# Chunked scan on eight cores: PE's addition to the running state moved ahead of the products inside the chunk

## The chip, the cores and the metric

The kernel runs on the eight NeuronCores of one Trainium2 chip. Each core works on its own 1280 tokens and exchanges nothing with the others. The metric is the device time of one execution in microseconds (us), that of the slowest core; smaller is better. Engines are named as in the profile: PE (TensorE, matrix products), PEld (its weight loads), DVE (VectorE), ACT (ScalarE), POOL (GpSimd) and SP (SyncE, which here only issues DMAs).

## The reference

One inference step of a trunk with four layers. Layers 0 and 2 mix tokens with a bidirectional Mamba-2 scan, layers 1 and 3 with a Fourier mixer; each is followed by a squared-ReLU MLP, with norms and modulation around both. The change lies in the scan, which goes over chunks of 128 tokens, per direction:

```python
    decay = jnp.exp(jnp.where(mask, seg, -jnp.inf))
    CB = jnp.einsum("bclgn,bcsgn->bclsg", Cc, Bc)
    y_diag = jnp.einsum("bclsg,bclsgr,bcsgr,bcsgrp->bclgrp", CB, decay, dtc, xc)
    decay_to_end = jnp.exp(cs[:, :, -1:] - cs)
    states = jnp.einsum("bclgn,bclgr,bclgrp->bcgrpn", Bc, decay_to_end * dtc, xc)
    chunk_decay = jnp.exp(cs[:, :, -1])

    def step(h, inp):
        s, d = inp
        return h * d[..., None, None] + s, h
...
    y_off = jnp.einsum("bclgn,bcgrpn,bclgr->bclgrp", Cc, h_starts, jnp.exp(cs))
    y = (y_diag + y_off).reshape(b, L, H, P)
```

`y_diag` are the products inside the chunk, `y_off` the product with the state before the chunk, and `h * d + s` the running state: decayed, then a chunk's share added. In the mixer the outputs of both directions and a skip term are summed, gated by SiLU(z), normed and projected.

## The kernel before, in words

Every engine has a program written out by hand, in one order, and engines wait for each other by counting semaphores alone. Each core has ten chunks. The heads come in four groups of eight, so the scan of a layer has 40 steps: step `y` is chunk `y % 10` of group `y // 10`. Direction 0 (forward) takes the chunks upwards. Direction 1 (backward) takes them downwards and runs ten steps ahead with its state, so that a step has the states of both directions for the same chunk. Its first ten additions, and two of direction 0, are made before the loop.

Step `y` on PE (lines 827 to 846) has two halves of four heads each. A half consists of these pieces, by function:

- `seg` (line 750), once per direction: the **mask products**, six matmuls that write the exponents of the decay matrix into PSUM; the last two have 512 columns.
- `y_before` (line 789): the product of C with the state before the chunk, one direction in each half, for step `y + 1`.
- `y_within` (line 767): the **products inside the chunk**, twelve matmuls with 64 weight columns (four heads: the skip diagonal and both directions). They wait for `mt`, the mix.
- `state_add` (line 730): the **addition to the state**, one matmul of 512 columns that adds a chunk's share onto the state kept in PSUM (`HB`, in the profile `pm`). The first half adds to direction 1 (chunk of step `y + 10`), the second to direction 0 (step `y + 2`). It waits for `xw`, POOL's weighed input, and for `kc`, the decay of the state on DVE; in the first chunk of a new sequence it starts the state afresh, and then waits not for `kc` but for `ho`.
- The second half ends with `gated_squares` (line 812, in three of ten steps: sums of squares for the norm) and `y_close` (line 802), which adds the product with the state to the step's output.

What the other engines do for it, each in its own order:

- ACT: `decay` (line 1080) takes exp of the mask exponents (`lt`, profile line L1087); `state_start` (line 1056) copies the state to SBUF before it changes (`hbf`, L879); `state_keep` (line 1044) copies out every second state for the result (`ho`, L879); `gated_squares` (L1102), at the end of the step after the one squared. For each half the decays stand first and the copy of the state behind them.
- DVE: in a step, in this order, `state_decay` of direction 1 (line 1340, multiplies the state in PSUM by its decay, `kc`), `gate`, `scale_before`, `mix` of the second half (line 1362, decay matrix times CB, 128x1024 bf16), `state_decay` of direction 0, `scale_before`, and `mix` of the next step's first half. So each state decay stands directly behind a mix. In the profile a mix is the DVE row 128x1024 bf16<-128x1024 bf16, a state decay the row pm<-pm 128x512 f32, or pm<-arena where the state has been loaded from DRAM to SBUF.
- POOL: `weigh` (line 382, profile line L386) multiplies x by its weight for the addition two chunks later. It has two buffers for each direction, so it waits for `hb`, the addition that frees one.

The waits stand in PE's program ahead of the first matmul of a piece, so what is written behind it comes later. In the first half of a step that order is:

```python
                    seg(4 * y + 3)
                    y_within(2 * y)
                    if y < 30:
                        state_add(1, y + 10)
```

Of the kernel before, what the change touches and what calls it, by code (L numbers as in the profile page):

```python
# [50 lines left out]
def emit(before, now):  # L51
# [25 lines left out]
    with contextlib.ExitStack() as st:  # L77
# [3 lines left out]
        def tick(name, *event, by=1):  # L81
            total[name] = total.get(name, 0) + by
            now[(name,) + event] = total[name]
            return by

        def at(name, *event):
            return before.get((name,) + event, 1)
# [131 lines left out]
        for s in range(50):  # L219
# [3 lines left out]
            if s >= 9 and (s - 9) < 40 and (s - 9) % 10 != 9:  # L223
                y = s - 9
# [19 lines left out]
        def chunk_of(d, n):  # L244

            return n % 10 if d == 0 else NCH - 1 - n % 10

        def fresh(d, n):

            return chunk_of(d, n) == (8, 9)[d]  # L250
# [203 lines left out]
        def pe_program(pe):  # L454
            tile = [0]

            def mm(out, lhsT, rhs, start, stop):
                return pe.matmul(out, lhsT, rhs, start=start, stop=stop, skip_group_check=True)  # L458
# [134 lines left out]
            def ssd(i):  # L593
# [136 lines left out]
                def state_add(d, n):  # L730
                    pe.wait_ge(S["xw"], at("xw", j, d, n))
                    if not fresh(d, n):
                        pe.wait_ge(S["kc"], at("kc", j, d, n))
                    elif n:
                        pe.wait_ge(S["ho"], at("ho", j, d, n - 1))
                    mm(HB[d], B_tm[n // 10][:, chunk_of(d, n), :], xwt[d][n % 2], fresh(d, n), False).then_inc(
                        S["hb"], tick("hb", j, d, n))
# [12 lines left out]
                def seg(u):  # L750
                    v, d = u // 2, u % 2
                    y, hq = v // 2, v % 2
                    g, c = y // 10, y % 10
                    jj0 = d * 32 + g * 8 + hq * 4
                    ck = slice(c * 128, (c + 1) * 128)
                    if u >= 2:
                        pe.wait_ge(S["lt"], at("lt", j, u - 2))
                    else:
                        pe.wait_ge(S["sz"], at("sz", j, 14))
                    for hh in range(4):  # L760
                        mm(SEG[d][:, hh * 128:(hh + 1) * 128], ecol[:, jj0 + hh:jj0 + hh + 1].to_broadcast([128, 128]),
                           cshlT[:, ck], hh == 0, False)
                    mm(SEG[d].rearrange("p (h l) -> p h l", h=4), nuhlT[:, ck],
                       ecol[:, jj0:jj0 + 4].unsqueeze(2).to_broadcast([128, 4, 128]), False, False)
                    mm(SEG[d], ident, negm[d], False, True).then_inc(S["seg"], tick("seg", j, u))

                def y_within(v):

                    y, hq = v // 2, v % 2
                    g, c = y // 10, y % 10  # L770
                    if hq == 0:
                        if y >= 2:
                            pe.wait_ge(S["yg"], at("yg", j, y - 2))
                        if c == 0:
                            pe.wait_ge(S["dg"], at("dg", j, g))
                        elif y == 1:
                            pe.wait_ge(S["sz"], at("sz", j, 15))
                    pe.wait_ge(S["mt"], at("mt", j, v))
                    for hh in range(4):
                        hl = hq * 4 + hh  # L780
                        p0 = (hl % 2) * 64
                        out = YB[y % 2][p0:p0 + 64, (hl // 2) * 128:(hl // 2 + 1) * 128]
                        xh = x_tm[g][:, c, hl * 64:(hl + 1) * 64]
                        mm(out, xh, diagD[g % 2][:, hl, :], hl < 2, False)
                        for d in range(2):
                            ins = mm(out, xh, MT[v % 2][:, d * 512 + hh * 128:d * 512 + (hh + 1) * 128], False, False)
                    ins.then_inc(S["ydone"], tick("ydone", j, v))

                def y_before(y, d):

                    if (y, d) not in befores:
                        return
                    g, c, n = y // 10, y % 10, step_of(d, y)
                    pe.wait_ge(S["hbf"], at("hbf", j, d, n))
                    if (y, d) in before_prev:
                        pe.wait_ge(S["yo"], at("yo", j, *before_prev[y, d]))
                    else:
                        pe.wait_ge(S["sz"], at("sz", j, 15))
                    mm(OB, CgT[g][:, c * 128:(c + 1) * 128], hst[hslot[d, n][0]], True, True).then_inc(
                        S["ob"], tick("ob", j, y, d))  # L800

                def y_close(y):
                    for d in range(2):
                        if (y, d) not in befores:
                            continue
                        pe.wait_ge(S["yo"], at("yo", j, y, d))
                        for t in range(4):
                            ins = mm(YB[y % 2][:, t * 128:(t + 1) * 128], yo[d][y % 2][:, t * 128:(t + 1) * 128], ident,
                                     False, True)
                    ins.then_inc(S["Y"], tick("Y", j, y))  # L810

                def gated_squares(y):

                    part = token_part(y % 10)
                    if part is None:
                        return
                    n = RANGES[part][1] - RANGES[part][0]
                    for h in range(2):
                        pe.wait_ge(S["sqg"], at("sqg", j, y, h))
                        for t in range(2):  # L820
                            ins = mm(PQ[32 * part:32 * part + 32, 0:n], ones_b[:, 0:32], sqg[h][:, t, 0:n], False, False)
                        ins.then_inc(S["sqg_mm"], tick("sqg_mm", j, y, h))
# [6 lines left out]
                for y in range(40):  # L829
                    seg(4 * y + 2)  # L830
                    if y < 39:
                        y_before(y + 1, 0)
                    seg(4 * y + 3)
                    y_within(2 * y)
                    if y < 30:
                        state_add(1, y + 10)
                    if y < 39:
                        seg(4 * y + 4)
                        y_before(y + 1, 1)
                        seg(4 * y + 5)  # L840
                    y_within(2 * y + 1)
                    if y >= 2:
                        gated_squares(y - 2)
                    if y < 38:
                        state_add(0, y + 2)
                    y_close(y)
                gated_squares(39)

# [745 lines left out]
```

## Time and profile before

| what | value |
|---|---|
| median of 3 runs | 2781.54 us (2778.97 to 2781.78) |
| the profiled execution | 2779.62 us |
| its span, slowest core (core 1) | 2778.1 us |
| spans of the eight cores | 2764.8 to 2778.1 us |
| PE busy | 2460.3 us, 89% of the span |
| DVE busy | 1070.2 us, 39% |
| ACT busy | 1003.3 us, 36% |
| POOL busy | 381.1 us, 14% |
| first scan, PE's first step to its last | some 324.6 to 543.5 us |
| second scan | some 1670.8 to 1891.3 us |

The profile is of the slowest core, all times from the start of its span. A row of the timeline shows instructions of one form that follow each other on an engine: start, length, engine, line, operation, how many, and in brackets how long the engine had been idle and who released it. All of PE's matmuls have line L458, since one helper records them. PE's matmuls are pipelined: a record is longer than the time until the next can start, so distances are read from start to start. The SBUF tensors are all parts of one, "arena", and the PSUM tensors are "pa" (the wide banks) and "pm" (the two states).

### The profile page before, as it was taken

The page shows a single profiled execution, that of the slowest core. Times are in us where ns is not written, and L with a number is a line of the kernel's source. Part 1 is how long each engine was busy: PE and PEld are TensorE (multiplying, and loading weights), DVE is VectorE, ACT ScalarE, POOL GpSimd, SP SyncE. Part 2 cuts the span into 40 slices and gives each one's busy share as a digit, 9 for nine tenths or more (in the row PEclk, how much of TensorE's full clock was granted, in tenths as well). Part 3 has the DMA queues.
Part 4 walks back from the last instruction along what each step waited for, and adds up shares of the span by engine and source line. Part 5 has one row for each costly group of instructions (what it writes and reads, how often), then busy time and mean ns, then how long its engine had stood idle before and what let it go on. Part 6 is the DMA issues. An engine that isn't in the chain of part 4 may idle for free.

```text
span 2778.1 us, 44629 instructions; the slowest of 8 cores (2764.8 to 2778.1 us)
## 1 busy us (share of the span) xinstructions
PE 2460.3 (89%) x17234; PEld 1331.5 (48%) x17234; DVE 1070.2 (39%) x1383; ACT 1003.3 (36%) x1275; POOL 381.1 (14%) x470
## 2 busy tenths in 40 slices
PE   1799899998999688999968989999799996979995
PEld 1455455553555333455535545555355542435552
DVE  0465487633320222331125727874332014143202
ACT  2466577504210313320045747771422014152101
POOL 1010455100110000011000034530011100000000
PEclk9999999998999899899989999999899998989998
DMA  8283322133665401467522323212266641023331
GB/s 181 47 139 67 80 78 74 62 57 66 118 113 97 106 1 31 86 113 140 116 54 46 54 51 102 74 59 59 44 122 114 115 88 41 16 38 61 61 61 76
DMA packets 66732, 215.87 MB, mean 78 GB/s; under 512 B 7520, under 2 KB 8928, under 8 KB 66528
## 3 DMA queue, kind: packets, MB, share of 16 engines
q0 software_dynamic: 42912, 151.28, 31.7%
q1 hardware_dynamic: 23616, 61.74, 6.5%
q8 instruction: 145, 2.38, 0.3%
q14 instruction: 59, 0.48, 0.1%
HBM read 332.78 MB, written 31.46 MB: 131 GB/s over the span
## 4 chain that ended last, share of the span: by engine, by line
PE 79%; ACT 8%; DVE 6%; issue 4%; DMA 3%; ACTq 0%; DVEq 0%; SPq 0%; POOL 0%; POOLq 0%
PE pa L458 74%; PE pm L458 5%; DVE arena L1147 3%; ACT arena L900 2%; ACT arena L889 2%; DMA arena<-xT 2%; DVE arena L1150 2%; ACT arena L1102 1%; DVE arena L1226 1%; DMA arena<-ssd_w_zx 1%; ACT arena L879 1%; ACT arena L894 0%; ACT arena L1087 0%; ACT arena L892 0%; DMA yT<-arena 0%
## 5 line engine op out<-in xcount | busy, mean ns | idle before, releaser
L458 PE MATMUL pa<-arena 128*128 128x512 bf16 (+4 forms) x14922 | 2336.7, 317 | 152.3 <-ACT arena L889 62.5
L458 PEld LDWEIGHTS pa<-arena 128*128 128x128 bf16 (+1 forms) x14922 | 1223.2, 100 | 1183.3 <-issue 333.3
L1150 DVE TENSOR_TENSOR arena<-arena 128x1024 bf16<-128x1024 bf16 (+4 forms) x408 | 342.7, 852 | 468.1 <-ACT arena L923 391.7
L1147 DVE SCALAR_TENSOR_TENSOR arena<-pa,arena 128x1279 f32<-128x1279 f32 (+2 forms) x160 | 202.3, 1281 | 540.7 <-PE pa L458 505.0
L458 PE MATMUL pm<-arena 128*128 128x2 bf16 (+3 forms) x2312 | 226.5, 218 | 140.9 <-ACT arena L900 36.6
L889 ACT ACTIVATE arena<-arena 128x1280 bf16<-128x1280 f32 x72 | 86.7, 1260 | 712.0 <-PE pa L458 683.8
L923 ACT ACTIVATE arena<-pa 128x1280 f32<-128x1280 f32 x128 | 158.4, 1237 | 412.6 <-PE pa L458 412.6
L386 POOL TENSOR_TENSOR arena<-arena 128x512 bf16<-128x512 bf16 x160 | 207.7, 1301 | 309.5 <-PE pm L458 286.6
L458 PEld LDWEIGHTS pm<-arena 128*128 128x128 bf16 x2312 | 125.9, 100 | 238.3 <-issue 198.4
L879 ACT ACTIVATE arena<-pm 128x512 bf16<-128x512 f32 (+3 forms) x354 | 203.2, 592 | 98.5 <-PE pm L458 96.9
L1147 DVE SCALAR_TENSOR_TENSOR arena<-arena 128x256 f32<-128x256 f32 (+3 forms) x210 | 173.9, 879 | 164.8 <-ACT arena L894 98.7
L1150 DVE TENSOR_TENSOR arena<-pa,arena 128x512 bf16<-128x512 f32 (+3 forms) x304 | 184.8, 620 | 131.6 <-PE pa L458 94.3
L1087 ACT ACTIVATE arena<-pa 128x512 bf16<-128x512 f32 x320 | 189.6, 599 | 124.2 <-PE pa L458 120.4
L366 POOL DMA_DIRECT2D arena<-ada_w x96 | 51.0, 532 | 863.1 <-PE pm L458 624.6
L366 POOL DMA_DIRECT2D arena<-mlp_w x128 | 68.0, 532 | 607.7 <-PE pa L458 556.3
L1150 DVE TENSOR_TENSOR pm<-pm,arena 128x512 f32<-128x512 f32 x128 | 89.0, 695 | 93.1 <-ACT arena L879 92.3
L900 ACT ACTIVATE arena<-arena 128x1024 bf16<-128x1024 f32 (+1 forms) x128 | 98.9, 820 | 24.5 <-DVE arena L1147 23.1
L1005 ACT ACTIVATE arena<-pa,arena 128x1280 f32<-128x1280 f32 x48 | 68.0, 1417 | 64.3 <-PE pa L458 64.3
L979 ACT ACTIVATE arena<-pa 128x1280 bf16<-128x1280 f32 x32 | 39.2, 1236 | 71.1 <-PE pa L458 71.0
L1018 ACT ACTIVATE arena<-arena 128x1280 bf16<-128x1280 f32 x48 | 60.4, 1259 | 5.3 <-DVE arena L1150 5.3
L1229 DVE CAST arena<-pa 128x1280 bf16<-128x1280 f32 x8 | 11.9, 1492 | 110.2 <-PE pa L458 110.2
L366 POOL DMA_DIRECT2D arena<-ssd_w_zx x32 | 17.0, 531 | 256.8 <-PE pa L458 185.4
(38 smaller groups left out, 268.1 us busy)
## 6 DMA issues: line engine op xcount, KB each, us to landing
arena<-mlp_w POOLq DMA_DIRECT2D x128, 512.0 KB, 7.1
arena<-ada_w POOLq DMA_DIRECT2D x96, 512.0 KB, 5.1
st_out<-arena SPq DMA_DIRECT2D x80, 256.0 KB, 2.1
arena<-ssd_w_zx POOLq DMA_DIRECT2D x32, 512.0 KB, 5.4
arena<-xT SPq DMA_DIRECT2D x16, 640.0 KB, 12.8
arena<-ssd_w_out POOLq DMA_DIRECT2D x16, 512.0 KB, 9.3
arena<-dftA SPq DMA_DIRECT2D x16, 512.0 KB, 7.5
x_spill<-arena SPq DMA_DIRECT2D x8, 640.0 KB, 8.1
```

Of the source, the lines that this page charges most:

```text
L366: pool.dma_start(out=slots[:, n % NSLOT, 0:src.shape[1]], in_=src).then_inc(S[w], tick(w, by=16))
L386: pool.tensor_tensor(out=h8(xwt[d][n % 2]), in0=h8(x_tm[g][:, c, :]), in1=perhead(wst, d, c, g), op=ALU.mult).then_inc(S["xw"], tick("xw", ...
L458: return pe.matmul(out, lhsT, rhs, start=start, stop=stop, skip_group_check=True)
L879: return act.activation(out=out, in_=in_, func=AF.Copy)
L889: act.activation(out=sqb[k % 2], in_=src[:, k, :], func=AF.Square).then_inc(S["sq"], tick("sq", q, k))
L900: ins = act.activation(out=hT[:, k, r0:r1], in_=tmpf[k % 2][:, r0:r1], func=AF.Identity, bias=mb[:, b_off + k, u:u + 1])
L923: act.activation(out=rt[ft % 2], in_=PA[ft % 2][:, 0:T], func=AF.Relu).then_inc(S["rt"], tick("rt", i, ft))
L1005: act.activation(out=cvb[t % 2], in_=PA[t % 2][:, 0:T], func=AF.Identity, bias=convb[:, ct:ct + 1], scale=convw[:, ct, 1:2]).then_inc(S["c ...
L1018: act.activation(out=out, in_=cvb[t % 2], func=AF.Silu).then_inc(S["cvs"], tick("cvs", j, t))
L1087: act.activation(out=LT[v % 2][:, d * 512:(d + 1) * 512], in_=SEG[d], func=AF.Exp).then_inc(S["lt"], tick("lt", j, u))
L1147: return dve.scalar_tensor_tensor(out=out, in0=in0, scalar=scalar, in1=in1, op0=op0, op1=op1)
L1150: return dve.tensor_tensor(out=out, in0=in0, in1=in1, op=op)
```

## The change

In each half of a step `state_add` stands ahead of `y_within`. In the first half they trade places; in the second half `state_add` passes `y_within` and `gated_squares`.

```diff
                     seg(4 * y + 3)
-                    y_within(2 * y)
                     if y < 30:
                         state_add(1, y + 10)
+                    y_within(2 * y)
                     if y < 39:
                         seg(4 * y + 4)
                         y_before(y + 1, 1)
                         seg(4 * y + 5)
+                    if y < 38:
+                        state_add(0, y + 2)
                     y_within(2 * y + 1)
                     if y >= 2:
                         gated_squares(y - 2)
-                    if y < 38:
-                        state_add(0, y + 2)
                     y_close(y)
```

The programs of ACT, DVE, POOL and SP are unchanged, instruction for instruction. On PE the second half of step 2 stood like this before. A row is one form of matmul with its outputs and the semaphores waited for; 128x128 and the 128x512 pair behind it are a `seg`, 64x128 is `y_within`, pm is `state_add`, and the rows that wait for s_yo are `y_close`.

```order
L458 MATMUL pa<-arena 128x128 [waits s_lt]
L458 MATMUL pa<-arena 128x128 x3
L458 MATMUL pa<-arena 128x512 x2
L458 MATMUL pa<-arena 64x128 [waits s_mt]
L458 MATMUL pa<-arena 64x128 x11
L458 MATMUL pm<-arena 128x512 [waits s_xw,s_kc]
L458 MATMUL pa<-arena 128x128 [waits s_yo]
```

Twelve products stood between the mask products and the wait for the state decay (s_kc). The same place in the changed kernel:

```order
L458 MATMUL pa<-arena 128x128 [waits s_lt]
L458 MATMUL pa<-arena 128x128 x3
L458 MATMUL pa<-arena 128x512 x2
L458 MATMUL pm<-arena 128x512 [waits s_xw,s_kc]
L458 MATMUL pa<-arena 64x128 [waits s_mt]
L458 MATMUL pa<-arena 64x128 x11
L458 MATMUL pa<-arena 128x128 [waits s_yo]
```

The wait for s_kc now comes directly behind the mask products, and the wait for the mix (s_mt) behind it. The second place is the second half of step 5, the first with sums of squares (the rows 32x512), before:

```order
L458 MATMUL pa<-arena 64x128 [waits s_mt]
L458 MATMUL pa<-arena 64x128 x11
L458 MATMUL pa<-arena 32x512 [waits s_sqg]
L458 MATMUL pa<-arena 32x512
L458 MATMUL pa<-arena 32x512 [waits s_sqg]
L458 MATMUL pa<-arena 32x512
L458 MATMUL pm<-arena 128x512 [waits s_xw,s_kc]
```

And in the changed kernel:

```order
L458 MATMUL pm<-arena 128x512 [waits s_xw,s_kc]
L458 MATMUL pa<-arena 64x128 [waits s_mt]
L458 MATMUL pa<-arena 64x128 x11
L458 MATMUL pa<-arena 32x512 [waits s_sqg]
L458 MATMUL pa<-arena 32x512
L458 MATMUL pa<-arena 32x512 [waits s_sqg]
L458 MATMUL pa<-arena 32x512
```

Here the addition has passed the four sums of squares as well.

## Rows read from the trace of the kernel before

**Rows 1.** The page: engine table, PE's part of it, and the chain by engine.

```profile
PE 2460.3 (89%) x17234; PEld 1331.5 (48%) x17234; DVE 1070.2 (39%) x1383; ACT 1003.3 (36%) x1275; POOL 381.1 (14%) x470
PE 79%; ACT 8%; DVE 6%; issue 4%; DMA 3%; ACTq 0%; DVEq 0%; SPq 0%; POOL 0%; POOLq 0%
```

**Rows 2.** Windows, both scans: length, busy us, PE's granted clock, DMA share, GB/s.

```profile
324.60:543.50 218.90, 208.70 (x2372) 124.48 (x2372) 167.19 (x249) 156.31 (x276) 93.48 (x67) 0.99 0.23 73
1670.80:1891.30 220.50, 210.30 (x2379) 125.40 (x2379) 168.13 (x250) 156.33 (x276) 92.71 (x67) 0.99 0.23 73
```

**Rows 3.** PE's waits, 324.6 to 543.5: us in total, times, longest.

```profile
PE pm L458 <- DVE pm L1150: 5.1, 8, 0.9
PE pa L458 <- DVE arena L1150: 4.2, 12, 2.3
```

**Rows 4.** Timeline of PE, step 7: last mask products, and an addition (pm).

```profile
365.47 0.56 PE L458 MATMUL pa<-arena 128*128 128x512 bf16 x3
...
367.78 0.38 PE L458 MATMUL pa<-arena 128*128 128x512 bf16 x1
...
368.55 0.39 PE L458 MATMUL pm<-arena 128*128 128x512 bf16 x1
...
370.53 0.38 PE L458 MATMUL pa<-arena 128*128 128x512 bf16 x1
```

**Rows 5.** Timeline, the other engines in the same step.

```profile
366.77 0.69 DVE L1150 TENSOR_TENSOR arena<-arena 128x1024 bf16<-128x1024 bf16 x1 [0.65 <-ACT arena L1087]
366.78 1.58 POOL L386 TENSOR_TENSOR arena<-arena 128x512 bf16<-128x512 bf16 x1 [0.96 <-PE pm L458]
367.38 0.69 DVE L1150 TENSOR_TENSOR pm<-pm,arena 128x512 f32<-128x512 f32 x1
...
368.31 0.60 ACT L1087 ACTIVATE arena<-pa 128x512 bf16<-128x512 f32 x1 [0.27 <-PE pa L458]
...
368.80 0.59 ACT L879 ACTIVATE arena<-pm 128x512 bf16<-128x512 f32 x1
...
369.09 1.59 POOL L386 TENSOR_TENSOR arena<-arena 128x512 bf16<-128x512 bf16 x1 [0.73 <-PE pm L458]
```

**Rows 6.** Timeline, step 8: mask product, decay of a loaded state, addition.

```profile
372.63 0.56 PE L458 MATMUL pa<-arena 128*128 128x512 bf16 x3
...
372.77 1.21 DVE L1150 TENSOR_TENSOR pm<-arena 128x512 f32<-128x512 f32 x1 [0.25 <-ACT arena L879]
...
374.13 0.38 PE L458 MATMUL pm<-arena 128*128 128x512 bf16 x1 [0.66 <-DVE pm L1150]
```

**Rows 7.** Timeline, step 5: a mix that starts while POOL weighs.

```profile
355.46 1.04 POOL L386 TENSOR_TENSOR arena<-arena 128x512 bf16<-128x512 bf16 x1 [2.08 <-PE pm L458]
355.90 1.16 DVE L1150 TENSOR_TENSOR arena<-arena 128x1024 bf16<-128x1024 bf16 x1
```

**Rows 8.** Timeline of PE, steps 5 and 9: additions behind ACT's long squares.

```profile
354.94 0.38 PE L458 MATMUL pm<-arena 128*128 128x512 bf16 x1 [0.86 <-DVE pm L1150]
...
377.08 0.38 PE L458 MATMUL pm<-arena 128*128 128x512 bf16 x1 [0.36 <-DVE pm L1150]
```

**Rows 9.** Timeline of PE: last mask product of the first half, steps 10 and 20.

```profile
382.53 0.55 PE L458 MATMUL pa<-arena 128*128 128x512 bf16 x2
...
438.18 0.55 PE L458 MATMUL pa<-arena 128*128 128x512 bf16 x2
```

**Rows 10.** Groups by line and form, PE, 382.5 to 438.2: sums of squares.

```profile
L458 PE MATMUL pa<-arena 128*32 128x512 bf16 x8 | 2.1, 382 | 0.0
```

**Rows 11.** Timeline of PE, step 32: last mask product, then the addition.

```profile
506.23 0.55 PE L458 MATMUL pa<-arena 128*128 128x512 bf16 x2
...
507.20 0.38 PE L458 MATMUL pm<-arena 128*128 128x512 bf16 x1
```

**Rows 12.** Windows at the first scan's opening, columns as in rows 2.

```profile
321.20:324.60 3.40, 1.03 (x7) 0.51 (x7) 1.99 (x3) 1.16 (x4) 0.00 (x0) 0.99 1.05 160
324.60:328.00 3.40, 3.35 (x24) 1.90 (x25) 1.33 (x2) 1.84 (x4) 0.01 (x1) 0.50 1.01 216
```

## The prediction
> **What bounds the kernel now.** I read the engine table first: PE is busy 89% of the span and carries 79% of the chain that ended last [rows 1]. Then the two scans, where alone the change acts: they fill 218.9 and 220.5 us of the span, and PE is busy 208.7 and 210.3 us in them [rows 2]. So PE bounds the scan too, nothing behind a scan hides a longer one (the output projection starts from its last step), and a wait of PE is paid in full. The list of PE's waits in the first scan shows few of them: 5.1 us, in 8 places, before an addition to the state, whose releaser is DVE's state decay, and 4.2 us for other DVE work [rows 3]. The question is what PE waits for when the addition stands one place earlier.
>
> The timeline of one quiet step gives the clockwork. I call S the start of the last mask product of a half; after it PE is free for the next thing 0.21 us later (the products are that far apart). The three S of the step stand at 365.47, 367.78 and 370.53: 2.31 us through a first half, 2.75 us through a second half with its closing, 5.06 us a step [rows 4]. In the old order the addition starts at 368.55, which is 0.77 after S, so the products inside the chunk take 0.56 of PE's time [rows 4]. From S = 365.47 the others follow: the mix starts at S+1.30 (366.77) and ends at S+1.99; the state decay behind it on DVE ends 0.61 after the mix (368.07); POOL's weighing starts at 366.78, and at 369.09 in the next half, 0.54 after the addition that frees its buffer [rows 5]. That state decay is the one that the next half's addition waits for.
>
> **The change part by part.** It adds and removes no instruction, no DMA and no semaphore; the rows of DVE, ACT, POOL and SP are the same ones. On PE each addition passes twelve products, in second halves also the gated squares' products where they occur. 30 additions of direction 1 and 38 of direction 0 move in each scan. Three things follow.
>
> *The addition meets a state decay that isn't ready.* PE may go on 0.15 us after the decay's end (373.98 to 374.13 in [rows 6]). For the second half that is 368.07 + 0.15 = 368.22, while PE is free at 367.78 + 0.21 = 367.99: a wait of 0.23 us. In the old order 0.56 us of products covered it. In a first half the interval ahead is 2.75 instead of 2.31, and the cover remains.
>
> *POOL now starts ahead of the mix.* In the old order POOL's weighing starts 0.01 us after the mix, and the mix keeps its 0.69 us while POOL needs 1.58 [rows 5]. The new addition of a first half stands at S+0.21, so POOL starts at S+0.75, 0.55 ahead of the mix. The trace has this case: POOL at 355.46 takes 1.04, and the mix that starts inside it takes 1.16 and ends 0.55 after POOL does [rows 7]. So the mix ends at 0.75 + 1.04 + 0.55 = S+2.34 instead of S+1.99, its state decay at S+2.95, and the second half's addition may start at S+3.10. PE is free for it at 2.31 + 0.21 = S+2.52. The wait is **0.58 us**. That delays the second half's POOL start to 0.21 + 0.58 + 0.54 = 1.33 after its own S, again just behind the mix at 1.30, so first halves stay covered.
> The Trainium skill (SBUF — State Buffer, section on two separate sides) has the port pair of DVE and GpSimd as a lock that the first one holds for its whole instruction while the other is fully blocked. By it the mix would end 0.69 after POOL, not 0.55, and each wait would be 0.14 us longer, some 7 us in all; the row's 0.55 goes into the sum, as it is this very pair.
>
> *Steps that aren't quiet,* per ten steps (one head group):
> - Eight second halves wait 0.58: 4.6 us.
> - The one whose state is read from SBUF has a slower decay: 1.21 us, and PE resumes at 374.13 where it is free at 372.63 + 0.21 = 372.84 [rows 6]. It waits 1.3 us. The one that starts a fresh state waits for no decay: 0.
> - ACT squares the gated output after three of ten steps. Where the squares are long, the state copy and decay behind them come late, and PE waited 0.86 and 0.36 us for two additions [rows 8]. Now those additions come 0.56 earlier, against a second half ahead of them that is 0.58 or 1.3 longer: 0.86 + 0.56 - 0.58 = 0.84, and for the other, whose old gap counts only from modelled ends, about 0.4.
> - Behind the fresh second half there is no wait, so POOL starts ahead of the mix there too; with 2.54 instead of 2.75 to the next S (one product with the state before is missing), its first half waits 3.10 - 2.75 = 0.35.
>
> New waits per ten steps: 4.6 + 1.3 + 0.84 + 0.4 + 0.35 = 7.5 us. What they replace: ten steps take 438.18 - 382.53 = 55.65 us [rows 9]. Without a wait they'd take ten times 5.06, less four pieces of 0.21 that two of the steps lack, plus 2.1 of products for the squares (eight of 512 columns, four of half of that, 0.21 each per 512) [rows 10]: 51.9. So 3.7 us are waits today, and **3.8 us** are added. The same relations, put to the old places, give back the old waits (1.3 - 0.56 = 0.74 at the loaded state, where the trace has 0.66), which is why I trust them.
>
> In the last ten steps no addition of direction 1 is left and POOL has nothing to start in a first half. In even steps the addition now starts at 507.20 where PE could take it at 506.23 + 0.21 [rows 11], 0.76 late, 0.56 of it covered. Uncovered: three even steps of 0.76, four odd ones of 0.23 + 0.21 (the missing product shortens the half) = 4.0, less three times the 0.2 that is there today: **3.4 us**.
>
> A scan gets 3 x 3.8 + 3.4 = 14.8 us longer, two scans 29.6. The profiled execution takes 2779.6 us (span 2778.1), so 2809.2; the median of the runs, 2781.5, stands 1.9 higher, and I write **2810 us**, 1.0% slower. Within 0.2%, or 5.6 us, a measurement couldn't tell it from no change.
>
> **The rivals.**
> 1. *POOL keeps behind the mix,* or the mix isn't slowed. Ordinary waits are then 0.23 (five odd steps) and 0.76 - 0.21 = 0.55 (three even ones): 2.8 per ten steps instead of 4.6, and no 0.35. The rest stays: 5.4 - 3.7 = 1.7 per ten steps, 8.5 a scan, **2797 us**. For it: only 0.01 us separated the two before. Against it: the weighing has waited for nothing but the addition. Chance 0.12.
> 2. *POOL wins in second halves too.* 1.33 against 1.30 is close. Then the mix ends at 1.33 + 1.04 + 0.55 = 2.92, the first half's addition may start at 2.92 + 0.61 + 0.15 = 3.68 against 2.75 + 0.58 + 0.21 = 3.54: 0.14 for some 24 halves, 3.4 a scan, **2817 us**. Chance 0.15, with the fuller lock above in the same place.
> 3. *The clock falls.* Before the first scan's opening PE was busy 1.03 of 3.4 us, and in the next 3.4 us the granted clock was 0.50, the lower of its two levels [rows 12]. If the two longest waits of each ten steps had that effect, 16 stretches would lose 1.7 us each: 27 us, **2836 us**. Against it: the scans hold their clock through today's waits of 0.86 (0.99 in [rows 2], which holds the opening). Chance 0.05. The Trainium skill (TensorE: Matmul & The Clock Gate, on a second failure mode) says that frequent short idles between groups of matmuls make the clock swing, which speaks for this rival.
> 4. *Not slower: the state chain was the bound.* An addition that lands 0.56 earlier lets ACT copy the state and DVE decay it earlier. If that set the waits of [rows 3], all 5.1 us would go in each scan: **2771 us**. It decides if ACT's copy starts when its state lands; the trace has it 0.49 behind the decay ahead of it on ACT (368.31, then 368.80), while the state that it copies was written in the first half of that step, ahead of 367.78 [rows 4, 5]. Chance 0.03; that gain and new waits cancel to within 5.6 us: 0.05.
>
> **How the numbers follow.** 0.60 is left for the forecast, 2803 to 2814 by a tenth of a microsecond either way in 0.58. The range takes in the first two rivals with those bounds, 2796 to 2822, and leaves out the clock and the cases that aren't slower. Faster by over 0.2%: 0.03; within: 0.05; slower: 0.60 + 0.12 + 0.15 + 0.05 = 0.92.
>
> **What would show it.** PE's waits for the state decay rise from 5.1 us in 8 places to some 25 us in about 35 in each scan; a quiet step takes 5.6 instead of 5.06 us; mixes of first halves take over 1 us and POOL's weighing there 1.04 instead of 1.58; the 55.65 us of ten steps become 59.4. It is wrong if quiet steps stay under 5.2 us, if the scans' clock falls below 0.97, or if time changes outside the scans.

## The result, and the profile after

The changed kernel takes 2814.5 us (median) where the kernel before takes 2780.7 us beside it: 1.0121 times as long, 95% interval 1.0101 to 1.0140. It is slower by some 34 us. One of the four executions of the changed kernel, at 2945.55 us, had one die at a lower clock, and like every such execution here it counts in no ratio. The profiled executions stand at 2815.25 and 2779.62 us.

The engine table and the chain by engine of the changed kernel, first; they answer to [rows 1]:

```profile
PE 2472.9 (88%) x17234; PEld 1329.7 (47%) x17234; DVE 1093.9 (39%) x1383; ACT 1003.8 (36%) x1275; POOL 366.2 (13%) x470
PE 77%; ACT 9%; DVE 7%; issue 4%; DMA 3%; ACTq 0%; DVEq 0%; SPq 0%; POOL 0%; POOLq 0%
```

PE has lost share of the chain to ACT and DVE, DVE is busy 24 us longer and POOL 15 us shorter, with the same instructions. To see where the time lies, the spans of both kernels were cut at the last mask product of the first half of step 0 and at the last closing of each scan. These are windows, with columns as in [rows 2], of the kernel before (core 1): first scan, between the scans, second scan, what follows.

```profile
325.88:543.52 217.64, 207.48 (x2367) 123.69 (x2365) 166.65 (x249) 155.80 (x275) 93.48 (x67) 0.99 0.22 72
543.52:1673.74 1130.22, 1020.43 (x6239) 540.50 (x6240) 361.28 (x432) 338.20 (x356) 97.18 (x166) 0.94 0.42 79
1673.74:1891.32 217.58, 207.38 (x2367) 123.83 (x2365) 166.89 (x249) 155.73 (x275) 92.71 (x67) 0.99 0.22 71
1891.32:2778.10 886.78, 792.64 (x4506) 410.20 (x4506) 241.33 (x237) 195.70 (x191) 50.16 (x95) 0.95 0.36 70
```

The same four windows of the changed kernel (core 3):

```profile
329.31:562.17 232.86, 211.97 (x2367) 122.07 (x2365) 179.49 (x249) 156.30 (x275) 85.43 (x67) 0.99 0.21 66
562.17:1691.39 1129.22, 1018.08 (x6240) 539.98 (x6240) 361.11 (x432) 337.84 (x356) 97.19 (x166) 0.94 0.42 79
1691.39:1923.94 232.55, 211.63 (x2367) 122.06 (x2365) 178.26 (x249) 156.23 (x275) 85.88 (x67) 0.99 0.20 65
1923.94:2813.70 889.76, 795.55 (x4506) 410.80 (x4506) 241.07 (x237) 195.71 (x191) 50.17 (x95) 0.95 0.35 69
```

The scans got 15.2 and 15.0 us longer, 30.2 together, at the same granted clock (0.99). The rest of the difference of the spans, 35.6 us, is 3.4 us ahead of the first scan (329.31 on core 3 against 325.88 on core 1; the eight cores of the kernel before start their scan at 316.3 to 327.3), 1.0 us less between the scans, and 3.0 us more behind the second. Between the scans core 1 of the kernel before takes some 3 us more than its other seven cores; by the median of the eight cores the changed kernel is 1.6 us longer there, not shorter.

A quiet step of the changed kernel shows how a scan gets longer. This is the timeline of step 13: PE's last mask products (406.94, 409.25, and 412.56 of the next step), its additions (pm), and POOL, DVE and ACT beside them; it answers to [rows 4, 5].

```profile
406.94 0.38 PE L458 MATMUL pa<-arena 128*128 128x512 bf16 x1
407.15 0.38 PE L458 MATMUL pm<-arena 128*128 128x512 bf16 x1
...
407.68 1.04 POOL L386 TENSOR_TENSOR arena<-arena 128x512 bf16<-128x512 bf16 x1 [1.17 <-PE pm L458]
...
408.23 1.03 DVE L1150 TENSOR_TENSOR arena<-arena 128x1024 bf16<-128x1024 bf16 x1 [0.71 <-ACT arena L1087]
...
409.19 0.69 DVE L1150 TENSOR_TENSOR pm<-pm,arena 128x512 f32<-128x512 f32 x1
...
409.25 0.38 PE L458 MATMUL pa<-arena 128*128 128x512 bf16 x1
410.02 0.38 PE L458 MATMUL pm<-arena 128*128 128x512 bf16 x1 [0.40 <-DVE pm L1150]
...
410.54 0.69 DVE L1150 TENSOR_TENSOR arena<-arena 128x1024 bf16<-128x1024 bf16 x1
410.55 1.59 POOL L386 TENSOR_TENSOR arena<-arena 128x512 bf16<-128x512 bf16 x1 [1.83 <-PE pm L458]
...
412.56 0.38 PE L458 MATMUL pa<-arena 128*128 128x512 bf16 x1
```

The first half's addition starts 0.21 after S, POOL 0.74 after S, and the mix, which starts 1.30 after S as ever, meets it and takes 1.03 instead of 0.69 us. The state decay behind it ends at 409.88, the addition of the second half starts at 410.02, and PE could have taken it at 409.25 + 0.21 = 409.46: a wait of 0.56 us. The step takes 412.56 - 406.94 = 5.62 us, before 5.06 [rows 4]. The profile prints 0.40 for this wait, because it counts from the modelled end of the matmul ahead; the start-to-start distance is the full price.

PE's waits in the first scan of the changed kernel, as in [rows 3]:

```profile
PE pm L458 <- DVE pm L1150: 18.6, 41, 0.8
PE pa L458 <- DVE arena L1150: 2.3, 1, 2.3
```

The groups by line and form of the mix and of POOL's weighing there (count, busy us, mean ns, idle time before), of the kernel before and then of the changed one:

```profile
L1150 DVE TENSOR_TENSOR arena<-arena 128x1024 bf16<-128x1024 bf16 x79 | 60.5, 766 | 27.5 <-ACT arena L1087 27.0
...
L386 POOL TENSOR_TENSOR arena<-arena 128x512 bf16<-128x512 bf16 x64 | 87.6, 1369 | 111.1 <-PE pm L458 111.1
```

```profile
L1150 DVE TENSOR_TENSOR arena<-arena 128x1024 bf16<-128x1024 bf16 x79 | 73.3, 928 | 29.8 <-ACT arena L1087 27.2 <-PE pa L458 1.0
...
L386 POOL TENSOR_TENSOR arena<-arena 128x512 bf16<-128x512 bf16 x64 | 79.5, 1243 | 132.3 <-PE pm L458 132.3
```

41 waits for a state decay where there were 8; a mix takes 928 ns in the mean and took 766; POOL's weighing takes 1243 and took 1369. The last mask products of the first halves of steps 10 and 20, which answer to [rows 9]:

```profile
389.45 0.38 PE L458 MATMUL pa<-arena 128*128 128x512 bf16 x1
...
449.21 0.38 PE L458 MATMUL pa<-arena 128*128 128x512 bf16 x1
```

Ten steps take 59.76 us, before 55.65.

### The profile page after: what moved, and what is told of

It is laid out like the page before. It is cut to its first block, busy times and chain, and to the rows that moved or that the text cites. A ratio compares the mean times of both kernels' runs of the same rounds, so it can differ in the third digit from the quotient of the medians.

```text
span 2813.7 us, 44629 instructions; the slowest of 8 cores (2798.1 to 2813.7 us)
## 1 busy us (share of the span) xinstructions
PE 2472.9 (88%) x17234; PEld 1329.7 (47%) x17234; DVE 1093.9 (39%) x1383; ACT 1003.8 (36%) x1275; POOL 366.2 (13%) x470
## 3 DMA queue, kind: packets, MB, share of 16 engines
q8 instruction: 145, 2.38, 0.3%
## 4 chain that ended last, share of the span: by engine, by line
PE 77%; ACT 9%; DVE 7%; issue 4%; DMA 3%; ACTq 0%; DVEq 0%; SPq 0%; POOL 0%; POOLq 0%
PE pa L458 72%; PE pm L458 5%; DVE arena L1147 3%; ACT arena L900 2%; ACT arena L889 2%; DMA arena<-xT 2%; DVE pm L1150 2%; ACT arena L879 2%; DVE arena L1150 1%; DVE arena L1226 1%; DMA arena<-ssd_w_zx 1%; ACT arena L1102 1%; ACT arena L1087 1%; ACT arena L894 0%; ACT arena L892 0%
## 5 line engine op out<-in xcount | busy, mean ns | idle before, releaser
L1150 DVE TENSOR_TENSOR arena<-arena 128x1024 bf16<-128x1024 bf16 (+4 forms) x408 | 366.6, 911 | 471.8 <-ACT arena L923 390.3
L386 POOL TENSOR_TENSOR arena<-arena 128x512 bf16<-128x512 bf16 x160 | 192.8, 1208 | 350.0 <-PE pm L458 328.8
```

The lines of the kernel that those rows point to most:

```text
L386: pool.tensor_tensor(out=h8(xwt[d][n % 2]), in0=h8(x_tm[g][:, c, :]), in1=perhead(wst, d, c, g), op=ALU.mult).then_inc(S["xw"], tick("xw", ...
L1150: return dve.tensor_tensor(out=out, in0=in0, in1=in1, op=op)
```

## The experiments

The theory to be tested has two parts. An addition that stands ahead of the products meets a state decay that DVE makes only behind a mix; and POOL, which that addition sets free, starts ahead of the mix and lengthens it. Rivals: every earlier addition costs, whatever it waits for; the collision with POOL plays no part; PE's order costs by itself. The times below are ratios to the kernel before, run beside them on the same chip; e4 and e6 to e8 ran on another chip than e1, e2, e3 and e5, so kernels of the two groups are compared by these ratios.

| kernel | ratio | 95% interval | at 2780 us |
|---|---|---|---|
| the change | 1.0121 | 1.0101 to 1.0140 | 2814 |
| e1, first halves only | 1.0018 | 1.0009 to 1.0027 | 2785 |
| e2, second halves only | 1.0093 | 1.0078 to 1.0108 | 2806 |
| e3, the change, POOL behind the mix | 1.0063 | 1.0051 to 1.0075 | 2798 |
| e4, before, POOL behind the mix | 0.9983 | 0.9970 to 0.9997 | 2775 |
| e5, the change, decay ahead of the mix | 0.9988 | 0.9972 to 1.0003 | 2777 |
| e6, before, decay ahead of the mix | 1.0042 | 1.0026 to 1.0059 | 2792 |
| e7, e5 with the skip diagonal split | 0.9940 | 0.9917 to 0.9963 | 2763 |
| e8, e6 with POOL behind the mix | 0.9979 | 0.9967 to 0.9991 | 2774 |

**Each half alone.** e1 makes the first hunk of the change, e2 the second and third.

> Only the first half's addition (direction 1) stands ahead of the products inside the chunk; the second half is as before. Forecast's theory (an addition pays where its state decay isn't ready, and in first halves it is ready): quiet steps stay at 5.06 to 5.1 us, although the mixes of second halves now take 1.03 us, as POOL starts ahead of them; only the additions behind ACT's long squares wait 0.5 us more. 2783 to 2789 us. Rival (every addition that stands earlier costs, wherever it is): half of the change's 34 us, some 2798 us.

> Only the second half's addition (direction 0) stands ahead of the products and the squares; the first half is as before. Forecast's theory: the waits in second halves come, but POOL still starts behind the mix in first halves, so they are 0.23 us in odd and 0.55 us in even steps and not 0.56 in all: 2.8 us per ten steps instead of 4.6, 2802 to 2808 us. Rival (the collision with POOL plays no part): the second half alone gives nearly all of the change, 0.56 in every step, 2811 us or more. Rival (every addition costs alike): 2798 us.

e1 costs 5 us, e2 26 us: the halves aren't alike, as the theory wants and the rival doesn't. PE's waits for a state decay in the first scan, of e1 and then of e2:

```profile
PE pm L458 <- DVE pm L1150: 9.8, 10, 1.4
```

```profile
PE pm L458 <- DVE pm L1150: 14.2, 28, 1.1
```

In e1 there are ten waits, long ones behind ACT's squares (the longest 1.4 us, before 0.9), and quiet steps wait for nothing, although the mixes of their second halves are slow. In e2 there is a wait in nearly every second half. Its size, from the last mask products of step 13 in e2:

```profile
403.21 0.38 PE L458 MATMUL pa<-arena 128*128 128x512 bf16 x1
...
405.52 0.38 PE L458 MATMUL pa<-arena 128*128 128x512 bf16 x1
...
408.50 0.38 PE L458 MATMUL pa<-arena 128*128 128x512 bf16 x1
```

The second half takes 2.98 us where 2.75 is what it needs: 0.23 us of wait, not 0.56. With POOL behind the mix in first halves, the wait has only the size of the uncovered state decay. The rival in which POOL plays no part had 0.56 here. In even steps the wait is longer, as expected: the addition of step 12 starts at 400.68, where PE could take it at 400.14.

**POOL kept behind the mix.** One more wait in POOL's weighing, on the mix of the half whose addition frees the buffer; e3 puts it into the changed kernel, e4 into the one before.

```diff
                     if n >= 2:
                         pool.wait_ge(S["hb"], at("hb", j, d, n - 2))
+                    if n >= (4, 12)[d]:
+                        pool.wait_ge(S["mt"], at("mt", j, 2 * (n - 4) + 2 if d == 0 else 2 * (n - 12) + 1))
```

> The changed kernel, where POOL's weighing also waits for the mix of the half whose addition frees its buffer, so that it never starts ahead of that mix. Forecast's theory (0.35 of the 0.56 us in a second half is the mix that POOL holds up): the mixes take 0.69 us again, second halves wait 0.23 in odd and 0.55 in even steps, step 7's 0.33 us goes: about 2 us per ten steps, 2799 to 2804 us. Rival (the mix's length doesn't matter, the wait is set elsewhere): 2814 us as the change.

> The kernel before with nothing changed but POOL's weighing, which also waits for the mix of its half. Forecast's theory (slow mixes add to the old waits behind ACT's squares only): the 10 or so slow mixes of a scan become 0.69 us, 2772 to 2779 us. Rival (POOL's later end delays an addition, or the old waits have another cause): no change, 2780, or slower.

e3 gives back 16 of the change's 34 us, 1 us more than expected. The mix's group in its first scan:

```profile
L1152 DVE TENSOR_TENSOR arena<-arena 128x1024 bf16<-128x1024 bf16 x79 | 56.7, 717 | 33.9 <-ACT arena L1089 25.3 <-PE pa L460 8.2
```

The last mask products of step 13 in e3:

```profile
402.18 0.38 PE L460 MATMUL pa<-arena 128*128 128x512 bf16 x1
...
404.49 0.38 PE L460 MATMUL pa<-arena 128*128 128x512 bf16 x1
...
407.46 0.38 PE L460 MATMUL pa<-arena 128*128 128x512 bf16 x1
```

The mix takes 717 ns in the mean, and the second half 2.97 us: the wait of 0.56 us has become 0.22. So the collision is worth about 0.34 us of each wait in an odd step, and nearly half of the whole change. In the kernel before (e4) the same edit gains 0.17%, just clear of no change: there only 12 of the 79 mixes of the first scan were slow (over 0.75 us), and the wait leaves 3.

**The state decay ahead of the mix.** e5 is the changed kernel with ACT copying the state between the two decays of a half, and DVE decaying it ahead of the half's mix; e6 is the same reorder on the kernel before.

```diff
                 for y in range(40):
-                    if y < 30:
-                        state_start(1, y + 10)
-                    if y <= 30:
-                        state_keep(1, y + 9)
                     decay(4 * y + 2)
-                    decay(4 * y + 3)
                     if y < 38:
                         state_start(0, y + 2)
                     if y < 39:
                         state_keep(0, y + 1)
+                    decay(4 * y + 3)
+                    if y < 39:
                         decay(4 * y + 4)
+                        if y < 29:
+                            state_start(1, y + 11)
+                        if y < 30:
+                            state_keep(1, y + 10)
                         decay(4 * y + 5)
...
-                    mix(2 * y + 1)
                     if y < 38:
                         state_decay(0, y + 2)
+                    mix(2 * y + 1)
                     if y < 39:
                         scale_before(y + 1, 1)
+                        if y < 29:
+                            state_decay(1, y + 11)
                         mix(2 * y + 2)
```

(The state decay of direction 1 at the head of DVE's step goes, and the first uses of direction 1 stand ahead of the loops.)

> The changed kernel, where ACT copies the state between the two decays of a half and not behind both, and DVE decays the state ahead of the half's mix and not behind it. Forecast's theory (the cost is the wait for a state decay that stands behind the mix): quiet steps are back at 5.06 us with the addition still ahead of the products, and the additions behind ACT's squares wait less than before: 2755 to 2775 us. Rival (the place of the addition on PE costs by itself, by weight loads, the clock or POOL): quiet steps stay above 5.3 us, 2800 us or more.

> The kernel before, its additions at their old places, with the same reorder of ACT and DVE as in e5 (state copy between the two decays, state decay ahead of the mix). The mix then starts about 1.4 to 1.9 us after S, and POOL, which starts 1.31 after S as the addition is late, is ahead of it. Forecast's theory (POOL's start against the mix's start decides): the mix of a second half ends some 2.9 us after S, and the products inside the chunk, due at 2.52, wait about 0.5 us for it: quiet steps 5.5 to 5.6 us, 2785 to 2812 us, clearly slower than e5. Rival (only the state decay matters): no waits in quiet steps, within 4 us of e5's 2772.

e5 takes away what the change cost: 2777 us, 2 us above the range that was expected, and not to be told from the kernel before (the interval holds 1). Its last mask products of step 13:

```profile
397.94 0.38 PE L458 MATMUL pa<-arena 128*128 128x512 bf16 x1
...
400.25 0.38 PE L458 MATMUL pa<-arena 128*128 128x512 bf16 x1
...
403.00 0.38 PE L458 MATMUL pa<-arena 128*128 128x512 bf16 x1
```

The halves take 2.31 and 2.75 us, as in the kernel before, with the addition ahead of the products. So the addition's place on PE costs nothing by itself, and the third rival falls. e6 has the same early state decay and the old place of the addition, and is slower than e5 by half a per cent. Its timeline in step 13: POOL, the mix, the last mask product, and the products inside the chunk that wait for the mix.

```profile
397.76 1.05 POOL L386 TENSOR_TENSOR arena<-arena 128x512 bf16<-128x512 bf16 x1 [1.21 <-PE pm L458]
397.90 1.45 DVE L1153 TENSOR_TENSOR arena<-arena 128x1024 bf16<-128x1024 bf16 x1
...
399.50 0.53 PE L458 MATMUL pa<-arena 128*64 128x128 bf16 x12 [0.36 <-DVE arena L1153]
```

S is 396.45 in this half: POOL starts 1.31 after it, as the late addition lets it, the mix 1.45 after it and so behind POOL. It takes 1.45 us, and now the products wait for the mix. A second half of step 13 takes 3.19 us here and 2.75 in e5. In this arrangement the earlier addition is the better one. In e5's step 13 POOL weighs from 398.68 to 399.72, so that the mix, which starts at 399.39, takes 0.88 us and ends 2.33 after S, in time for the products; in e6 it ends 2.90 after S.

> e6, where POOL's weighing also waits for the mix of the half, so that it can't start ahead of it. Forecast's theory: mixes take 0.7 us, quiet steps are 5.06 us with the additions at their old places, 2762 to 2776 us, near e5 and below e6. Rival (only the state decay matters): no difference to e6.

e8 adds e3's wait to e6 and takes its loss away (2774 us against 2792): again POOL's start against the mix's start decides. With that wait the old place of the addition is as good as the new one in e5 (0.9979 and 0.9988).

**What e5 still waited for.** In e5, step 4 of each ten has a mix of up to 2.2 us beside POOL's skip diagonal; step 14 in its timeline:

```profile
401.99 1.90 POOL L392 TENSOR_TENSOR arena<-arena 128x1024 bf16<-128x1024 bf16 x1
402.47 1.96 DVE L1153 TENSOR_TENSOR arena<-arena 128x1024 bf16<-128x1024 bf16 x1
...
404.58 2.23 PE L458 MATMUL pa<-arena 128*64 128x128 bf16 x25 [0.98 <-DVE arena L1153]
```

e7 computes the diagonal in four pieces of two heads, in the loop's steps 5 to 8 of each ten:

```diff
-                    if y in (5, 15, 25):
-                        skip_diagonal(y // 10 + 1)
+                    if y < 30 and 5 <= y % 10 <= 8:
+                        skip_diagonal(y // 10 + 1, y % 10 - 5, 4)
```

> e5, with POOL's skip diagonal (one operation of 1.9 us once in ten steps) cut in four pieces of two heads, one in each of four steps. What e5 still waits for in a group of ten is 1.1 us in step 4, where a mix takes up to 2.2 us beside that operation. Theory: that wait goes, 3 times in each scan, 5 to 7 us in all: 2764 to 2768 us. Rival (the wait comes from ACT's squares, which fall in the same step): no change from e5's 2772.

The last mask products of steps 10 and 20 in e7:

```profile
378.37 0.38 PE L463 MATMUL pa<-arena 128*128 128x512 bf16 x1
...
431.28 0.38 PE L463 MATMUL pa<-arena 128*128 128x512 bf16 x1
```

Ten steps take 52.91 us; in e5 they take 53.95, so about the 1.1 us that step 4 waited are gone. That is some 6 us for the six groups of ten that have it. The ratios of e5 and e7 differ by more, some 13 us, and the time is 1 us below what was expected; where the rest comes from stays open. e7 is the fastest kernel of the study, 0.60% under the kernel before (interval 0.37 to 0.83%), with the addition at the changed place. The split diagonal wasn't tried with the addition at its old place, so its gain can't be put down to the change.

## Why the prediction was right, and where it was off

Forecast: 2810 us, between 2796 and 2822; measured: 2814.5. The mechanism held: the addition waits for a state decay, and POOL's earlier start holds that decay up. Three terms of the sum were off, two of them by about the same amount in opposite directions, and a loss outside the scans was put at nothing.

- *The uncovered decay and the slowed mix, 0.58 us in an ordinary second half.* Measured 0.56 in step 13. Its two parts were told apart: 0.23 in e2 and 0.22 in e3 are the uncovered decay (0.23 forecast for odd steps), the rest is the mix. The mix ended 2.32 after S (409.26 against 406.94; 2.34 forecast). The first rival, POOL behind the mix, was priced at 2797 us; e3 sets up its condition and takes 2798.
- *POOL behind the mix in second halves.* 410.55 against a mix at 410.54: 0.01 us decided it as forecast, and the second rival stayed out of step 13. In steps 14 and 24 POOL came first, by 0.03 us.
- *The length of the collision.* POOL ends at 408.72 and the mix at 409.26, 0.54 later: the one that starts first wins, but the mix's whole 0.69 isn't added behind it. The Trainium skill (SBUF — State Buffer, section on two separate sides) has the first one hold a lock for its whole instruction while the other is fully blocked. By it the mix would end 0.15 us later; in who wins the trace agrees with it, for the length the measurement decides.
- *The state read from SBUF, 1.3 us.* This term was too large: in step 18 the wait is 0.78. The sum took 1.21 us for the length of such a decay [rows 6]. In the kernel before, POOL was weighing when it started, and it ended 0.56 after POOL's end, as a slowed mix does:

```profile
371.84 1.58 POOL L386 TENSOR_TENSOR arena<-arena 128x512 bf16<-128x512 bf16 x1 [1.17 <-PE pm L458]
```

In the changed kernel that weighing is over in time, and the decay takes 0.69. These are step 18's weighing, S of its second half, the decay and the addition, and the next first half's addition:

```profile
437.25 1.04 POOL L386 TENSOR_TENSOR arena<-arena 128x512 bf16<-128x512 bf16 x1 [1.16 <-PE pm L458]
...
438.60 0.38 PE L458 MATMUL pa<-arena 128*128 128x512 bf16 x1
...
438.76 0.69 DVE L1150 TENSOR_TENSOR pm<-arena 128x512 f32<-128x512 f32 x1
...
439.59 0.38 PE L458 MATMUL pm<-arena 128*128 128x512 bf16 x1 [0.61 <-DVE pm L1150]
...
443.06 0.38 PE L458 MATMUL pm<-arena 128*128 128x512 bf16 x1 [0.77 <-DVE pm L1150]
```

- *The addition behind ACT's squares in step 9, about 0.4 us.* This term was too small by as much: in step 19 the wait is 0.94 (443.06, where PE could take it at 441.91 + 0.21). The addition comes 4.46 after S of the half ahead, and 4.45 in the kernel before (377.08 [rows 8] against 372.63 [rows 6]). So what the one addition no longer waits, the next one does, and the two misses cancel. The sum of ten steps owes that to no merit of its terms.
- *Ten steps.* Forecast 55.65 + 3.8 = 59.4 us, measured 59.76. The sums of squares were sized at 2.1 us and take 2.5 (0.54, 0.97 and 0.97 from the first of their products to what follows, in both kernels). So 3.4 us and not 3.7 were waits before; the new waits are 7.5, as forecast, and 4.1 were added in these ten steps. The other two groups of ten with additions of direction 1 added 3.5 and 3.7, the last ten steps 3.4, as forecast.
- *Two scans, 29.6 us.* Measured 30.2. About 1.0 of it is no wait: 20 products of the last step take 2.46 us in the first scan and 2.38 in the second, at a granted clock of 0.69 and 0.71; before they took 2.00 and 1.83, at 0.88 and 1.00. The 29.2 us that are left are the forecast's waits.
- *PE's waits.* 25 us in about 35 places was forecast, 18.6 in 41 came. The view counts less for each wait than it costs (0.40 for 0.56), which the sum had allowed for and this line of the prediction had not.
- *Nothing outside the scans.* This step missed. Behind the second scan the changed kernel's profiled core takes 3.0 us longer. The windows of 20 us behind the second scan, of the kernel before and then of the changed one:

```profile
1891.30:1911.30 20.00, 17.31 (x84) 8.39 (x84) 11.36 (x20) 3.84 (x7) 0.60 (x1) 0.91 0.35 93
```

```profile
1924.00:1944.00 20.00, 17.51 (x75) 7.99 (x76) 11.35 (x20) 3.85 (x7) 0.60 (x1) 0.78 0.34 93
```

PE is busy as long, but at a granted clock of 0.78 instead of 0.91, and gets 75 matmuls done instead of 84. In the 20 us from its own last closing of the second scan each of the eight cores of the kernel before was granted 0.91, and each of the eight of the changed kernel 0.77. The prediction's third rival had the clock fall inside the scans, where it held at 0.99; it fell at their ends, from the last step on. Two cores of one program, e3, differ in the same way at this place (core 0, then core 6):

```profile
1908.50:1928.50 20.00, 17.45 (x76) 7.97 (x76) 11.36 (x20) 3.84 (x7) 0.60 (x1) 0.79 0.34 93
```

```profile
1903.30:1923.30 20.00, 17.45 (x86) 8.39 (x86) 11.36 (x20) 3.84 (x7) 0.60 (x1) 0.88 0.34 93
```

So the difference doesn't need other instructions or another order. The kernel before has it too, on its core 1 behind the first scan (0.76, where its other seven cores have 0.91). What in the changed kernel brings it on every core stays open.

- *The fourth rival* (the state chain was the bound) fell with the result. What brings the state decay earlier is its copy's place on ACT and its own on DVE (e5), not the addition's on PE.

## What to carry to other kernels

Moving an instruction to an earlier place on the bounding engine moves its wait with it: what stood between the two places was cover, and its length has to be set against how late the operand is. Then look at whom the moved instruction sets free: here POOL started half a microsecond earlier, ahead of a DVE operation instead of behind it, and that was nearly half of the loss. If the operand is made earlier first (e5), the same move is free; against e6 it is even the better place, against e8 it is no better. And an operation's length in a trace can hold someone else's: the 1.21 us of [rows 6] were 0.69 of its own.

## What the runs showed of the hardware

A weighing on POOL and a bf16 mix on DVE that meet are served by who comes first, and 0.01 us can decide: DVE first, 0.69 us for the mix and 1.58 for POOL [rows 5]; POOL first, 1.04 for POOL and, for the mix, 1.03 us in the changed kernel's step 13 and 1.45 in e6's, both ending 0.54 after POOL's end. In the old order that 0.01 us fell to DVE in quiet steps, with nothing in the program to ensure it; a wait on the mix (e3, e8) does. A state decay whose state lies in SBUF meets POOL in the same way: 0.69 us when POOL is done, 1.21 in [rows 6], and 1.50 in e3's step 18, where POOL starts 0.10 ahead of it (432.40 and 432.50). A state decay whose state lies in PSUM keeps its 0.69 us beside a weighing [rows 5].
